# Fourteen ring slots instead of eighteen, three passes for two more blocks, and another order on VectorE

## The diff under test

Both 192-row experts' 128-row blocks become split blocks. Their low halves go to four buffers of their own (`wlo`), in the place of four ring slots, and the raw pieces stay whole for the 64-row block. The ring has 14 slots. On VectorE the weighed tokens of a coming split block are now made first, then the low half of one piece of weights, then the low half of the tokens, then the other pieces, and `gate_up` behind them.

```diff
-    RAW_AT = (128, 136, 144, 152, 96, 104, 112, 120, 0, 8, 16, 24, 48, 56, 64, 72, 176, 184)
+    RAW_AT = (128, 136, 144, 152, 96, 104, 112, 120, 0, 8, 16, 24, 48, 56)
     HIGH_AT = (32, 40, 160, 168)
+    LOW_AT = (64, 72, 176, 184)
...
+    wlo = [sb(f"wlo{i}", at_kb, [P, HALF, F], F32R) for i, at_kb in enumerate(LOW_AT)]
...
-    split = [i > 0 and rows == P and sum(b[3] == w for b in plan) == 1 for i, (_, _, rows, w) in enumerate(plan)]
+    split = [i > 0 and rows == P for i, (_, _, rows, _) in enumerate(plan)]
+    shared = [sum(b[3] == w for b in plan) > 1 for _, _, _, w in plan]
...
+    def low_of(i, part):
+
+        return wlo[high_no[i, part] % NHIGH] if shared[i] else raw_lo[piece_no[i, part] % NRAW]
...
                 pe.wait_ge(table_lo_ready, WHI0 + n + 1)
-                return whi[n % NHIGH], raw_lo[piece_no[i, part] % NRAW]
+                return whi[n % NHIGH], low_of(i, part)
...
-                    if RAW_AT[n] == 176:
-                        sp.wait_ge(sel_used, 2)
...
-            def weights_low(of):
+            def weights_low(of, parts=slice(0, None)):
...
-                        tt(raw_lo[piece][:], raw[piece][:], whi[to % NHIGH][:].bitcast(F32), ALU.subtract)\
-                            .then_inc(table_lo_ready, 1)
+                    tt(low_of(i, part)[:], raw[piece][:], whi[to % NHIGH][:].bitcast(F32), ALU.subtract)\
+                        .then_inc(table_lo_ready, 1)
...
                     hidden_low(i - 1)
-                weights_low(parted_behind[i, "up_a"])
                 if i + 1 < NP_ and split[i + 1]:
                     weigh_tokens(i + 1)
+                    weights_low(parted_behind[i, "up_a"], slice(0, 1))
+                    tokens_low(i + 1)
+                    weights_low(parted_behind[i, "up_a"], slice(1, None))
+                else:
+                    weights_low(parted_behind[i, "up_a"])
                 gate_up(i)
-                if i + 1 < NP_:
-                    if split[i + 1]:
-                        tokens_low(i + 1)
-                    else:
-                        weigh_tokens(i + 1)
+                if i + 1 < NP_ and not split[i + 1]:
+                    weigh_tokens(i + 1)
                 weights_low(parted_behind[i, "up_b"])
```

More of the change, by code:

```diff
@@ L2184, in tokens_low @@
                 tt(xw_lo[:], xprod[:], xw_hi[:].bitcast(F32), ALU.subtract).then_inc(xw_ready, 1)
-            def weights_low(of):
[L2187 to L2191, removed]
-                        tt(raw_lo[piece][:], raw[piece][:], whi[to % NHIGH][:].bitcast(F32), ALU.subtract)\
-                            .then_inc(table_lo_ready, 1)
+            def weights_low(of, parts=slice(0, None)):
+                for i, part in [(steps[n][0], part) for n in of for part in step_parts[steps[n][1]]][parts]:
+                    piece, to = piece_no[i, part] % NRAW, high_no[i, part]
+                    dve.wait_ge(table_hi_ready, WHI0 + to + 1)
+                    tt(low_of(i, part)[:], raw[piece][:], whi[to % NHIGH][:].bitcast(F32), ALU.subtract)\
+                        .then_inc(table_lo_ready, 1)
             def hidden_low(i):
```

## What the kernel has to compute

```python
def expert_block(args):
    xblk, e = args
    hid = jax.nn.silu(xblk @ w1[e]) * (xblk @ w3[e])   # 1024 -> 512, twice
    return hid @ w2[e]                                 # 512 -> 1024
yb = lax.map(expert_block, (xb, block_expert))
y = yb.reshape(cap, d) * slot_gate[:, None]
out = jnp.zeros((t + 1, d), y.dtype).at[slot_tok].add(y)[:t]
```

## Baseline

| what | value |
|---|---|
| profiled execution, its own time | 1425.3 us |
| its span in the trace | 1423.6 us |
| mean granted TensorE clock | 0.93 |
| TensorE matmul busy | 1273.8 us (89%) |
| VectorE busy | 735.8 us (52%) |
| ScalarE busy | 477.5 us (34%) |
| chain that ended last | PE 74%, DVE 13%, ACT 5%, issue 3%, DMA 3% |
| DMA moved | 282.37 MB, mean 198 GB/s |

### Its profile

The page is one execution under the profiler, slowest core; times in us unless marked ns, Lnnn a source line. Parts: engine busy times, 40 slices in busy tenths (PEclk is TensorE's granted clock), DMA queues, the critical chain, the costliest instruction groups (busy, mean ns, idle before and its releaser), DMA issues.

```text
span 1423.6 us, 14872 instructions
## 1 busy us (share of the span) xinstructions
PE 1273.8 (89%) x5499; PEld 849.3 (60%) x5499; DVE 735.8 (52%) x988; ACT 477.5 (34%) x649; POOL 398.1 (28%) x489
## 2 busy tenths in 40 slices
PE   4999998999699998999996499999999999999990
PEld 4444447777488765888885356666545656455540
DVE  5699999738433233244535746555215553045513
ACT  3200021334422343334332035544224443144413
POOL 6087869999000000000000002322112222122210
PEclk8999997999899999999997599999999999999995
DMA  9000410332330130001016777999999999899936
GB/s 308 37 1 0 148 59 1 104 104 89 113 143 1 66 128 0 30 30 60 30 48 257 282 276 278 386 393 391 400 355 373 398 394 402 319 355 401 385 134 254
DMA packets 68234, 282.37 MB, mean 198 GB/s; under 512 B 12320, under 2 KB 20592, under 8 KB 43584
## 3 DMA queue, kind: packets, MB, share of 16 engines
q1 hardware_dynamic: 56256, 259.82, 46.9%
q0 software_dynamic: 8384, 17.21, 5.0%
q10 hardware_dynamic: 3520, 4.36, 0.8%
HBM read 260.91 MB, written 29.88 MB: 204 GB/s over the span
## 4 chain that ended last, share of the span: by engine, by line
PE 74%; DVE 13%; ACT 5%; issue 3%; DMA 3%; SPq 1%; POOL 0%; ACTq 0%; POOLq 0%; DVEq 0%
PE bank L690 11%; PE bank L692 11%; PE bank L691 11%; PE bank L560 6%; DVE raw_lo L1698 6%; PE bank L943 5%; PE bank L514 5%; PE bank L646 4%; PE bank L914 4%; PE bank L570 4%; PE bank L907 3%; PE bank L734 2%; PE bank L770 2%; ACT whi L1636 2%; PE bank L783 1%
## 5 line engine op out<-in xcount | busy, mean ns | idle before, releaser
L1698 DVE TENSOR_TENSOR raw_lo<-raw,whi 128x2048 fp32r<-128x2048 f32 x78 | 175.2, 2288 | 121.3 <-ACT whi L1636 121.1
L1296 POOL DMA_INDIRECT h_rows<-yb,rows_of_block x34 | 54.9, 1616 | 430.0 <-ACT yb L1616 430.0
L1695 DVE SCALAR_TENSOR_TENSOR yT<-conv_in,taps,yT 128x1024 f32<-128x1024 f32 x120 | 165.6, 1380 | 4.4
L1636 ACT ACTIVATE whi<-raw 128x2048 fp32r<-128x2048 f32 x78 | 144.5, 1905 | 4.9 <-DMA raw<-moe_w 4.9
L914 PE MATMUL bank<-raw,xw 128*64 128x512 f32 x576 | 130.8, 596 | 0.0
L1695 DVE SCALAR_TENSOR_TENSOR hid<-hid,gate_of_row,bank 64x512 f32<-64x512 f32 (+1 forms) x34 | 25.1, 740 | 181.1 <-PE bank L692 94.7
L560 PE MATMUL bank<-xT,slab 128*128 128x512 f32 x256 | 113.1, 605 | 1.5 <-ACTq L1389 1.5
L690 PE MATMUL bank<-whi,xw_hi 128*128 128x512 f32 x208 | 91.5, 440 | 24.3 <-DVE xw_lo L1698 24.3
L1290 POOL DMA_INDIRECT xg<-xn_rows,rows_of_block x34 | 74.8, 2201 | 95.3 <-DVE rows_of_block L1692 65.9
L1270 POOL MEMSET upper<- 128x128 f32 x1 | 0.2, 206 | 344.1 <-PE bank L692 344.1
L692 PE MATMUL bank<-whi,xw_lo 128*128 128x512 f32 x208 | 88.4, 425 | 0.0
(11 more groups left out here) (331 smaller groups left out, 2580.7 us busy)
## 6 DMA issues: line engine op xcount, KB each, us to landing
raw<-moe_w SPq DMA_DIRECT2D x192, 1024.0 KB, 17.1
h<-x SPq DMA_DIRECT2D x16, 512.0 KB, 6.9
slab<-w_in SPq DMA_DIRECT2D x3, 2048.0 KB, 14.1
slab<-xk_w SPq DMA_DIRECT2D x2, 2048.0 KB, 10.2
slab<-xv_w SPq DMA_DIRECT2D x2, 2048.0 KB, 10.0
slab<-w_out SPq DMA_DIRECT2D x2, 2048.0 KB, 8.6
w_rows<-xq_w SPq DMA_DIRECT2D x8, 512.0 KB, 3.5
h_rows<-h SPq DMA_DIRECT2D x8, 512.0 KB, 2.8
```

What stands on the lines that cost most here:

```text
L1636: nc.scalar.activation(whi[to % NHIGH][:], raw[piece % NRAW][:], ACT.Copy)\
L1695: return V.scalar_tensor_tensor(out=out, in0=a, scalar=s, in1=b, op0=op0, op1=op1)
L1698: return V.tensor_tensor(out, a, b, op)
```

## Timing with the edit

New time over old: 1.0032, so close to no change.

The changed kernel takes 1429.17 us in the median of 12 runs (1424.44 to 1430.8), the one before 1423.86 us in the runs beside it (12 runs). The ratio is 1.0032, with a 95% interval from 1.0019 to 1.0045: slower by about 4.6 us. 11 us faster were forecast.

The account below looks back on a forecast made before the run. TensorE was taken to be on the chain with DMA close behind, and DMA to bind after the change. Most of 24.3 us of waits plus some 9 us made 33 us; a third, 11 us, would arrive: 1417 us, range 1400 to 1436.

Parts of the forecast that it names:

- TensorE waits 24 us for the low half of the tokens before the up products: Experts' stage, nearly every three-pass block: TensorE waits 24.3 us in all for `xw_lo`; most of it should go.
- TensorE alone would end 33 us earlier: TensorE's own gain from the removed waits and three passes: 33 us, somewhat more if the granted clock of 0.93 rises.
- TensorE would lose its lead over the last load and become bound by DMA: End of the experts' stage: TensorE loses a lead of roughly 20 us over the last load; DMA then binds.
- Loads will end about when they did: Expert weight loads: traffic unchanged and saturated at 387 GB/s, so their end was expected to stay about the same.
- a queue that starts four pieces later: Start of the ring, fourteen slots instead of eighteen: four pieces are 11 us of DMA work, delaying the queue by that.
- A third of the 33 us: Whole kernel: the part of TensorE's 33 us gain expected to arrive in the time, 11 us.
- The new order was taken to cost nothing: VectorE, token products and low half before the second weight piece: most of 24.3 us saved, no cost listed.
- Two more blocks in three passes save some 9 us of TensorE: The 192-row experts' 128-row blocks: 24 products each fall from about 21.2 to 16.6 us, some 9 us for two.
- The queue runs dry near each 192-row expert: Load queue at each 192-row expert: six slots held through its second block leave it dry for some microseconds.
- The prediction's strongest way to the other side: Held slots starve the queue 15 us at each 192-row expert, the start loses 11 us, nothing regained: about 1440 us.

## Afterwards

### Why the prediction was wrong

The main cause, shown: the change makes the loads of the expert weights set the end of this kernel, and makes them end later. The weights are 192 MB in 1 MB pieces, and from 900 to 1020 us the DMA engines move 393 to 395 GB/s in every variant with whole loads, with a busy share of 1.02. With the change the last piece landed 640.2 us after the first was issued, against 625.3 us before, 14.9 us later. TensorE's last product had started 13.4 us behind the last landing, and that margin is 0.3 us now. So its own gain, 39.9 us when the loads of both kernels are halved (1382.68 against 1422.53 us), was replaced by waits for loads, and the kernel became 4.6 us slower. In the profiled executions the stage of the experts accounts for 1.8 us of that (first issue to last down product 640.5 against 638.7 us). The rest lies ahead of it, where the profiled executions differ by up to 8.4 us though the code there computes the same in all; whether it belongs to the change stays open.

Point by point:

- TensorE waits 24 us for the low half of the tokens before the up products, and the new order removes most of it: right. With the order alone (18 slots, no further three-pass blocks) the wait vanished but for 6.6 us of another kind, and the kernel took 0.9967 of the time before (0.9949 to 0.9985).
- TensorE alone would end 33 us earlier, more if the clock rises: right in kind, and 39.9 us was measured with halved loads. The pair of a 64-row and a 128-row block takes 30.5 instead of 34.3 us, 3.8 us less, of which about 2 were the wait; the granted clock rose from 0.93 to 1.00 in the same window.
- TensorE would lose its lead over the last load and become bound by DMA: right. The lead was taken as roughly 20 us and was 13.4 us.
- "Loads will end about when they did": this is the step that failed. The prediction counted 11 us for a queue that starts four pieces later, and then put the end of the loads where it had been, as though the queue would catch up with its traffic unchanged. It hardly does while it is full. With the ring cut to 14 slots and nothing else the 27th load landed 10.6 us later than before and the last one 13.4 us, and the kernel took 1.005 of the time before (1.003 to 1.0071), though nothing on TensorE had changed. Four pieces at 387 GB/s are 10.8 us, so the price was in hand.
- "A third of the 33 us" is a share that no term of the prediction gives. Loads that end when they did would have left at most the lead to win, 13.4 us as measured; loads that end 14.9 us later leave nothing.
- The new order was taken to cost nothing. At the first block, which has a 128-row block right behind it, it puts the gate multiplication behind the tokens' low half and one more piece of weights; the next block waits for it, TensorE stands 5.4 us instead of 2.8 and then runs at the lower clock, and the slots come free later. With block 0 put back into the old order, in the otherwise changed kernel, the 27th load landed 5.6 us earlier and the last one 4.3 us (635.9 instead of 640.2), and the kernel came level with the one before (0.9992, 0.9972 to 1.0011).
- Two more blocks in three passes save some 9 us of TensorE: 6 to 7 us reached the end, but by another way. Without them, in the otherwise changed kernel, the last load landed 7.2 us later and the kernel took 1.0076 (1.0048 to 1.0104): the six slots that a 192-row expert holds came free later, and the longest wait of the engine that issues the loads was 20.8 instead of 18.0 us at each of the two.
- The queue runs dry near each 192-row expert: seen, but no cost of the change. The longest wait for a slot there is 18.0 us at each, and it was 19.2 and 21.6 us before. The loads' lag behind the kernel before rose from 18.3 us (67th piece) to 22.4 (91st), and was back at 16.7 at the 127th; it was 14.9 at the end.

In landings of the last load: 625.3 us before; +13.4 for the ring and +5.6 for the order, each alone; 647.4 with both, so 3.1 more than their sum; -7.2 for the three passes; 640.2. The 5.6 us of the order alone are the least sure of these: its 151st load landed 0.1 us later than before and its 191st 3.2 us earlier, and only the last one was late.

The prediction's strongest way to the other side had named the right place, the start of the ring and the slots of the 192-row experts, and priced it at 1440 us. The start was a real loss. The 15 us that it counted at each of those experts were no new cost: the issue of loads stood 18.0 us there, and just as long before the change.

### What to carry to other kernels

Where the DMA engines are full for most of a stage and the last load sets its end, the end is near the moment at which they become full, plus the bytes over the rate. Buffers given up, or anything that delays the first release of a buffer, are then largely paid: four 1 MB slots cost 13.4 us at the last load, and of 5.6 us lost at the first blocks 4.3 arrived. Speed on the compute engines is then worth no more than their lead over the last load. Before pricing a faster engine, measure that lead: here 13.4 us was the whole of what could be won without moving the loads. Halving the loads, with every instruction of the compute engines left in its shape, gives wrong outputs but tells in one run what the engines could do by themselves.

### What the runs showed of the hardware

- One core moves 393 to 395 GB/s over 120 us with the DMA share at 1.02; in the changed kernel 42.3 of its 47.2 MB went through the queue of the weight loads, and the rest were mostly gathers and scatters of rows. The Trainium skill, "DMA: Bandwidth & Descriptors", section "Where 436 GB/s comes from", gives about 358 GB/s per core, half of what it states for the stack, and says that it binds for loads from HBM; the runs, with this one core at work, lie 10% above that and below its 435 GB/s for the ports, and the measurement decides.
- A 1 MB load lands after 25.0 us in the full stretch and after about 5 us on an idle queue (828.5 to 833.6 for the first load behind the ring's first filling in the changed kernel). Landing time here is a length of queue: with VectorE's new order alone it was 30.1 us in the same stretch at 394 GB/s.
- TensorE's waits cost more than themselves. In the changed kernel it stood 2.7 to 4.7 us ahead of seven of its three-pass down products, and these took 7.3 to 8.6 us, with matmul steps of 0.43 us at first; those without a wait, and one behind 2.06 us, took 5.6 to 5.8 us, with steps of 0.23 us. So each such wait cost 1.6 to 2.8 us on top. In the kernel before no such product waited.
